# Two causal attentions: the second and fourth diagonal key tile of a block in one step

### Which function is being tuned?

```python
# branch A: 8 heads of 64; index scores choose the keys of each query
index = jnp.where(causal[None], index, NEG)
_, idx = lax.top_k(index, topk)
valid = idx <= q_pos[None, :, None]
sc = jnp.einsum('bqhd,bqkhd->bhqk', qb, k_sel).astype(jnp.float32) * scale
sc = jnp.where(valid[:, None], sc, NEG)
p = jax.nn.softmax(sc, axis=-1).astype(v.dtype)
o_a = jnp.einsum('bhqk,bqkhd->bqhd', p, v_sel)

# branch B: 8 heads, query and key of 96, value of 64
sc = jnp.einsum('bqhd,bkhd->bhqk', qb, k).astype(jnp.float32) * scale
sc = jnp.where((key_pos[None, :] <= q_pos[:, None])[None, None], sc, NEG)
p = jax.nn.softmax(sc, axis=-1).astype(v.dtype)
o_b = jnp.einsum('bhqk,bkhd->bqhd', p, v)
```

### What does the change do?

Steps now carry a tuple of key tiles. In each block the tiles 4c+1 (384 columns per head) and 4c+3 (128 columns) form one step: the fourth tile's scores go to the columns 0 to 127 of the banks, which the second tile leaves free, and one exponential runs over all 512 columns of both heads. Tile 4c+2 follows as the last step of the block. Masks and value products are still made for each tile. An attention has 144 steps. Functions not shown in the diff are unchanged.

```diff
--- before.py
+++ after.py
@@ -1016,10 +1016,11 @@
             def dve_attention():
                 for n in range(N + LAG + 1):
                     if n < N and masked[n]:
-                        mask, lo, hi = mask_of(steps[n])
                         dve.wait_ge(at_p.s, b_p + n + 1)
-                        dve.tensor_tensor(out=pT[n % NP][:, :, lo:hi], in0=pT[n % NP][:, :, lo:hi],
-                                          in1=mask.unsqueeze(1).to_broadcast([128, 2, hi - lo]), op=ALU.mult).then_inc(at_m.s, 1)
+                        for mask, lo, hi in mask_of(steps[n]):
+                            inst = dve.tensor_tensor(out=pT[n % NP][:, :, lo:hi], in0=pT[n % NP][:, :, lo:hi],
+                                                     in1=mask.unsqueeze(1).to_broadcast([128, 2, hi - lo]), op=ALU.mult)
+                        inst.then_inc(at_m.s, 1)
                     m = n - LAG - 1
                     if m >= 0 and m == last[block_of[m]]:
                         k = block_of[m]
@@ -1061,45 +1062,51 @@
             return {"pe": pe_attention(), "act": act_attention(), "dve": dve_attention()}, leave
 
 
-        pair_steps = [(c, b, j) for c in range(4) for b in range(4) for j in range(4 * c + 4)]
+        pair_steps = [(c, b, js) for c in range(4) for b in range(4) for js in [(j,) for j in range(4 * c + 1)] + [(4 * c + 1, 4 * c + 3), (4 * c + 2,)]]
+
+        def causal_pieces(step):
+            c, b, js = step
+            for j in js:
+                lo = max(j - 4 * c, 0) * 128
+                yield j, lo, 0 if j > js[0] else lo, 512 - lo
 
         def causal_span(step):
-            c, b, j = step
-            return max(j - 4 * c, 0) * 128, 512
+            c, b, js = step
+            return 0 if len(js) == 2 else max(js[0] - 4 * c, 0) * 128, 512
 
         def pair_scores(qT_of, kT_of, diagonal=False):
 
             def score_pass(step, ps):
-                c, b, j = step
-                lo, hi = causal_span(step)
-                bias = diagonal and j >= 4 * c
-                for h in range(2):
-                    inst = pe.matmul(ps[:, h, lo:hi], lhsT=kT_of(2 * b + h)[:, j * 128:(j + 1) * 128], rhs=qT_of(2 * b + h)[:, c * 512 + lo:c * 512 + hi],
-                                     start=True, stop=not bias, skip_group_check=True)
-                if bias:
+                c, b, js = step
+                for j, lo, at, n in causal_pieces(step):
+                    bias = diagonal and j >= 4 * c
                     for h in range(2):
-                        inst = pe.matmul(ps[:, h, lo:lo + 128], lhsT=cbig[:, :], rhs=identb[:, :], start=False, stop=True, skip_group_check=True)
+                        inst = pe.matmul(ps[:, h, at:at + n], lhsT=kT_of(2 * b + h)[:, j * 128:(j + 1) * 128], rhs=qT_of(2 * b + h)[:, c * 512 + lo:(c + 1) * 512],
+                                         start=True, stop=not bias, skip_group_check=True)
+                    if bias:
+                        for h in range(2):
+                            inst = pe.matmul(ps[:, h, at:at + 128], lhsT=cbig[:, :], rhs=identb[:, :], start=False, stop=True, skip_group_check=True)
                 return inst
             return score_pass
 
         def crossed_values(vals):
 
             def value_pass(step, po, p_, start, stop):
-                c, b, j = step
-                lo, hi = causal_span(step)
-                for h in range(2):
-                    inst = pe.matmul(po[:, h, lo:hi], lhsT=vals[:, j, b, 64 * h:64 * h + 128], rhs=p_[:, h, lo:hi], start=start, stop=stop, skip_group_check=True)
+                b = step[1]
+                for j, lo, at, n in causal_pieces(step):
+                    for h in range(2):
+                        inst = pe.matmul(po[:, h, lo:512], lhsT=vals[:, j, b, 64 * h:64 * h + 128], rhs=p_[:, h, at:at + n], start=start, stop=stop, skip_group_check=True)
                 return inst
             return value_pass
 
         def pair_values(vals):
             def value_pass(step, po, p_, start, stop):
-                c, b, j = step
-                lo, hi = causal_span(step)
-                for h in range(2):
-                    pe.matmul(po[h * 64:(h + 1) * 64, 0, lo:hi], lhsT=vals[:, j, 2 * b + h, :], rhs=p_[:, h, lo:hi], start=start, stop=stop, skip_group_check=True)
-                for h in range(2):
-                    inst = pe.matmul(po[h * 64:(h + 1) * 64, 1, lo:hi], lhsT=ones[:, 0:64], rhs=p_[:, h, lo:hi], start=start, stop=stop, skip_group_check=True)
+                b = step[1]
+                for j, lo, at, n in causal_pieces(step):
+                    for h in range(2):
+                        pe.matmul(po[h * 64:(h + 1) * 64, 0, lo:512], lhsT=vals[:, j, 2 * b + h, :], rhs=p_[:, h, at:at + n], start=start, stop=stop, skip_group_check=True)
+                    for h in range(2):
+                        inst = pe.matmul(po[h * 64:(h + 1) * 64, 1, lo:512], lhsT=ones[:, 0:64], rhs=p_[:, h, at:at + n], start=start, stop=stop, skip_group_check=True)
                 return inst
             return value_pass
 
@@ -1501,9 +1508,8 @@
                 part(({"sp": placed(cq_load[0]["sp"], (at(7.5), at(8.5), at(9.5))), "pool": placed(cq_load[0]["pool"], (at(9.5), at(11.5), at(13.5)))}, nothing), None, None))
 
             def mask_A(step):
-                c, b, j = step
-                lo, hi = causal_span(step)
-                return maskT[:, mt_off[c] + j * 512 + lo:mt_off[c] + j * 512 + hi], lo, hi
+                c, b, js = step
+                return [(maskT[:, mt_off[c] + j * 512 + lo:mt_off[c] + (j + 1) * 512], at, at + n) for j, lo, at, n in causal_pieces(step)]
             dve.wait_ge(ix_late.s, 16 * len(sel_order))
             act.wait_ge(ix_late.s, 16 * len(sel_order))
             part_memory = ([keep[:, 512 * k:512 * k + 512].bitcast(BF16).rearrange("p (a t) -> p a t", a=2) for k in range(NP)],
@@ -2020,7 +2026,7 @@
                     run(part(latent_heads_stage(ps_, cqT, wuq, 3, False, qbT, GC_QB, (CQB, SQB), None, None, None)),
                         part(filler_stage(16, [1, 2, 3, 5, 6, 7, 9, 10, 11, 13, 14, 15], 20, 2, lambda k: fw2[k], pairs[3][:, 1, :], [yT[1][:, k // 2, (k % 2) * 1024:(k % 2 + 1) * 1024].bitcast(F32) for k in range(3)])))
             with ExitStack() as pt:
-                run(part(attention_stage(pt, pair_steps, pair_scores(lambda h: qbT[0:96, h, :], lambda h: kbT[0:96, h, :], True), crossed_values(vbu), causal_span, 96 ** -0.5, lambda step: None, yT[1], True, lambda step: step[0] >= 1 and step[:2] != (3, 3), z_ld[0])), part(heads_begin("qm", [pairs[0], pairs[1]], hT, 2.0, [(at_p.s, at_p.b + 159), (at_p.s, at_p.b + 160)]), None, None), part(fetch_stage(0, zb_d[:, :, :], yT[1][:]), -1.0, -0.9), part(fetch_stage(1, zm_d[:, :, :], yT[2][:])))
+                run(part(attention_stage(pt, pair_steps, pair_scores(lambda h: qbT[0:96, h, :], lambda h: kbT[0:96, h, :], True), crossed_values(vbu), causal_span, 96 ** -0.5, lambda step: None, yT[1], True, lambda step: step[0] >= 1 and step[:2] != (3, 3), z_ld[0])), part(heads_begin("qm", [pairs[0], pairs[1]], hT, 2.0, [(at_p.s, at_p.b + len(pair_steps) - 1), (at_p.s, at_p.b + len(pair_steps))]), None, None), part(fetch_stage(0, zb_d[:, :, :], yT[1][:]), -1.0, -0.9), part(fetch_stage(1, zm_d[:, :, :], yT[2][:])))
 
 
         wg = ring(es, "wg", [128, 3, 8, 128], BF16, 2)
```

### What did one profiled run look like?

One profiled execution on the slowest core, in us unless ns is written; L12 is line 12 of the kernel. 1 busy time (PEld: TensorE's weight loads), 2 busy tenths in 40 slices (PEclk: granted clock), 3 DMA queues, 4 the chain that ended last, 5 costly groups with the idle time before them and its releaser, 6 DMA issues.

```text
span 1247.7 us, 23057 instructions; the slowest of 8 cores (1242.6 to 1247.7 us)
## 1 busy us (share of the span) xinstructions
PE 1073.8 (86%) x6422; PEld 482.5 (39%) x6504; DVE 893.1 (72%) x1343; ACT 872.3 (70%) x1405; POOL 351.1 (28%) x633
## 2 busy tenths in 40 slices
PE   2878887999996978889897987778999978999998
PEld 1542333444442432222254544433433433444444
DVE  5768888999998757677747655629876556778743
ACT  3757886999996658899954755688999586443300
POOL 3353333344445751000034266600000100223300
PEclk9988998999997988999989998989999999999999
DMA  8512331144557610000034462130000311666896
GB/s 223 167 37 64 75 69 35 28 109 123 150 146 177 122 41 14 2 1 2 1 71 104 144 182 73 60 135 1 1 1 2 102 35 56 203 190 195 224 310 224
DMA packets 158090, 121.55 MB, mean 97 GB/s; under 512 B 36496, under 2 KB 131856, under 8 KB 157712
## 3 DMA queue, kind: packets, MB, share of 16 engines
q1 hardware_dynamic: 141552, 90.18, 27.5%
q10 hardware_dynamic: 16416, 29.89, 7.0%
HBM read 87.34 MB, written 28.31 MB: 93 GB/s over the span
## 4 chain that ended last, share of the span: by engine, by line
PE 56%; ACT 13%; issue 11%; DVE 10%; DMA 4%; POOL 2%; SPq 1%; PEldq 1%; ACTq 1%; DVEq 0%; PEld 0%; POOLq 0%
PE bank L325 34%; PE bank L1077 7%; PE bank L1091 3%; ACT sb_pT L1010 3%; PE bank L1100 3%; PE bank L1269 2%; ACT sb_keep L1010 2%; PE bank L1255 2%; DMA sb_stg<-w_in 2%; DVE sb_keep L1306 2%; ACT sb_keep L1353 2%; PE bank L1102 2%; POOL sb_wb L274 1%; SPq L295 1%; PE bank L741 1%
## 5 line engine op out<-in xcount | busy, mean ns | idle before, releaser
L325 PE MATMUL bank<-sb_wb,sb_hT 128*128 128x512 bf16 (+2 forms) x1003 | 197.3, 352 | 23.5 <-DVEq L80 7.8
L1407 DVE TENSOR_SCALAR_CACHE_REDUCE sb_keep<-sb_irow,sb_bmid 128x384 bf16<-128x384 f32 (+2 forms) x144 | 169.8, 1246 | 4.9 <-POOL sb_bmid L1370 3.5
L1010 ACT ACTIVATE sb_pT<-bank 128x1024 bf16<-128x1024 f32 (+3 forms) x176 | 151.9, 905 | 16.2 <-PE bank L1081 7.6
L1010 ACT ACTIVATE sb_keep<-bank 128x1024 bf16<-128x1024 f32 (+3 forms) x160 | 134.0, 919 | 13.7 <-PE bank L1077 12.2
L325 PEld LDWEIGHTS bank<-sb_wb,sb_hT 128*128 128x128 bf16 x1024 | 94.8, 102 | 112.6 <-issue 38.9
L1021 DVE TENSOR_TENSOR sb_keep<-sb_keep,sb_maskT 128x1024 bf16<-128x1024 bf16 (+3 forms) x160 | 97.0, 625 | 45.9 <-ACT sb_keep L1010 45.0
L274 POOL TENSOR_TENSOR sb_wb<-sb_stg,sb_gk 128x1024 bf16<-128x1024 f32 (+1 forms) x42 | 78.8, 1882 | 78.1 <-DMA sb_stg<-w_in 38.9
L1077 PE MATMUL bank<-sb_qbT,sb_kbT 96*128 96x512 bf16 (+3 forms) x320 | 87.4, 355 | 14.2 <-ACT sb_pT L1010 12.4
L274 POOL TENSOR_TENSOR sb_wg<-sb_stg,sb_gk 128x1024 bf16<-128x1024 f32 x9 | 17.5, 1947 | 280.7 <-DMA sb_stg<-w_in 178.2
L1289 ACT ACTIVATE sb_keep<-bank 128x1024 bf16<-128x1024 f32 (+3 forms) x86 | 76.8, 917 | 23.6 <-PE bank L1255 22.1
L325 PE MATMUL bank<-sb_yT,sb_wbn 128*128 128x512 bf16 x376 | 88.2, 379 | 0.8 <-PEq L80 0.4
(11 more groups left out here) (263 smaller groups left out, 2096.3 us busy)
## 6 DMA issues: line engine op xcount, KB each, us to landing
sb_stg<-w_in SPq DMA_DIRECT2D x57, 512.0 KB, 5.1
sb_keep<-x SPq DMA_DIRECT2D x16, 512.0 KB, 5.7
ga<-sb_maskT SPq DMA_DIRECT2D x32, 256.0 KB, 2.7
out<-sb_oo ACTq DMA_DIRECT2D x32, 256.0 KB, 5.4
sb_hg<-ga ACTq DMA_DIRECT2D x29, 256.0 KB, 4.1
sb_hr<-gb ACTq DMA_DIRECT2D x25, 256.0 KB, 4.3
sb_stg<-w_br SPq DMA_DIRECT2D x24, 256.0 KB, 4.4
sb_wb<-x SPq DMA_DIRECT2D x17, 256.0 KB, 7.3
```

Source lines behind the costliest of these rows:

```text
L325: inst = pe.matmul(ps_ap, lhsT=lhs_of(kc), rhs=rhs_of(kc), start=(kc == 0), stop=(kc == kch - 1))
L1010: act.activation(out=pT[n % NP][:, :, lo:hi], in_=pairs[n % 2][:, :, lo:hi], func=AF.Exp, scale=float(scale)).then_inc(at_p.s, 1)
L1407: dve.tensor_scalar(out=jv[r][:, 0:(i + 1) * 128], in0=row(i), scalar1=mid[:, c:c + 1], scalar2=0.0, op0=ALU.is_ge, op1=ALU.add, accum_out ...
```

### How fast was the old version?

| | us |
|---|---|
| median of 3 executions | 1254.33 (1252.1 to 1255.6) |
| the profiled execution, its own time | 1248.87 |
| its span, slowest core (cores 1242.6 to 1247.7) | 1247.7 |
| TensorE busy | 1073.8 (86%) |
| VectorE busy | 893.1 (72%) |
| ScalarE busy | 872.3 (70%) |
| exponentials of A (L1010), starting 464.1 to 621.8 | 134.0 |
| exponentials of B and of the third attention (L1010), starting 814.4 to 1036.5 | 151.9 |
| ScalarE busy in 580 to 623 (A) | 40.92 of 43 |
| TensorE busy in the same stretch | 38.90 of 43 |
| ScalarE busy in 920 to 960 (B) | 37.83 of 40 |
| TensorE busy in the same stretch | 38.09 of 40 |

### What did the forecast say?

ScalarE's exponentials were taken to set the pace in both attentions, which lie on the chain of waits. One step fewer per block saves 8 us in A and 5 in B, 13 us together: 1241.3 us, range 1235 to 1250 us.

### What happened to the run time?

Faster: a run takes 0.86% less time than it did.

The kernel takes 1242.48 us (median of 4, 1239.32 to 1245.71) against 1254.18 us before, a ratio of 0.9914 (95% interval 0.9888 to 0.994): 11.7 us less. The profiled execution took 1241.12 us, its cores 1230.7 to 1239.4 us. Where executions of a kernel had the cores of one die at a lower granted clock and took longer, its median is that of the others.

The account below looks back on a forecast made before the run.

Parts of the forecast that it names:

- That ScalarE sets the pace in A and a full exponential costs 0.90 us more: Late blocks of attention A: ScalarE busy nearly all the time; a further 128x1024 exponential costs about 0.90 us.
- About 0.65 us per block in A, less in the short first blocks, 8 us in all: End of each block in attention A: 10.56 us becomes 9.9 us, about 0.65 us saved; 8 us over A.
- 0.6 us per block in B, 5 us in all: End of block in attention B: 0.6 us saved in each of 12 blocks, 5 to 7 us, say 5.
- That the four blocks of eight tiles in B gain nothing: Attention B: VectorE's reciprocals and products, some 8.8 us, outlast the blocks of eight tiles, so those four gain nothing.
- The sum, 13 us and 1241.3 us: Whole kernel: 8 us from A and 5 us from B all reach the end, giving 1241.3 us.
- That the longer turn of the joined step makes ScalarE wait 0.6 us, the case for slower: Before the joined step, ScalarE waits 0.6 us per block; 32 blocks at 0.2 us net loss, 1261 us; slower 0.04.

### Why the prediction came out right in its total and wrong in its parts

**Main cause.** Joining the second and fourth diagonal tile takes one step out of each of 32 blocks, and with it one turn of TensorE that ScalarE could not cover. Before, TensorE worked without a gap at the end of a block; in A the step of 128 columns held 0.38 us of exponential but 0.72 us of TensorE's time, 0.56 us of it value products of a full tile three steps back. With the exponential of the joined step made as two instructions again the kernel kept the whole gain (ratio 0.9903, against 0.9914 for the change), so it is not the number of exponentials: one more costs 0.04 to 0.06 us. With only the order of the tiles changed the kernel took 1.0018 of the time before. That what went with the step was TensorE's work, and not the hand-over of the banks, is read from its missing gap; no run made the value products alone shorter.

**That ScalarE sets the pace in A and a full exponential costs 0.90 us more: right.** It is 0.90 to 0.92 us from start to start before and after.

**About 0.65 us per block in A, less in the short first blocks, 8 us in all: the first about right, the second wrong.** From its first exponential to that of the next block (median of the cores) a block of sixteen tiles took 15.20 us and takes 14.62 to 14.79 us, but the short ones gain more: one of eight tiles took 8.30 us and takes 7.39 us. Four blocks together gained 1.8 us at sixteen tiles (60.3 to 58.5 us), 2.7 at twelve (46.6 to 43.9), 3.2 at eight (33.2 to 30.0) and 2.4 at four (16.2 to 13.8). A fell from 156.3 to 145.7 us, 10.6 us. The reason in a block of eight tiles, from the timeline of TensorE and ScalarE before (core 2):

```profile
499.21 0.41 PE L1100 MATMUL bank<-sb_keep,sb_qiT 128*64 128x512 bf16 x2 [0.37 <-DVE sb_keep L1021]
499.43 0.41 PE L1102 MATMUL bank<-sb_keep,sb_ones 128*64 128x512 bf16 x2
499.77 0.39 PE L1077 MATMUL bank<-sb_irow 64*128 64x512 bf16 x2
...
500.32 1.02 ACT L1010 ACTIVATE sb_keep<-bank 128x1024 bf16<-128x1024 f32 x1 [0.93 <-PE bank L1077]
```

In a block of eight tiles the scaling of the block before (two products on VectorE, 0.7 us each) comes behind the mask of the fifth tile, the first on the diagonal; in a block of sixteen it falls on full tiles and is made up for before the diagonal. So here VectorE's masks are late, TensorE waits 0.37 us for one inside the turn of the shortest step, and ScalarE waits 0.93 us. The same place after, ScalarE of core 2:

```profile
499.07 2.45 ACT L1010 ACTIVATE sb_keep<-bank 128x1024 bf16<-128x1024 f32 x3
501.72 2.95 ACT L1010 ACTIVATE sb_keep<-bank 128x1024 bf16<-128x1024 f32 x3 [0.20 <-PE bank L1084]
```

The turn in which TensorE waited for the mask no longer stands between ScalarE and its next scores. The step that failed here was to take the block of sixteen tiles for the best case without looking at a short one.

**0.6 us per block in B, 5 us in all: the mechanism right, the size not.** B fell from 157.3 to 154.6 us, 2.7 us; with the change in B alone it stood at 154.4 us and the kernel gained 1.1 us, within noise. A block of sixteen tiles gains 14.92 - 14.59 = 0.33 us, and twelve times that is 4.0 us. Two cores of eight gained 4.3 us, six less, and on these the granted clock was low in a costlier place (below). The step that failed is the term of 0.6 us per block, put at nearly A's figure. The short step's turn was there in B too, 955.97 - 955.32 = 0.65 us against 0.38 us of exponential, and TensorE had no gap (kernel before, core 0):

```profile
955.32 0.28 PE L1077 MATMUL bank<-sb_qbT,sb_kbT 96*128 96x128 bf16 x2
955.43 0.28 PE L1081 MATMUL bank<-sb_identb,sb_cbig 128*128 128x128 bf16 x2
955.54 0.59 PE L1091 MATMUL bank<-sb_pT,sb_vbu 128*128 128x512 bf16 x2
955.97 0.60 PE L1077 MATMUL bank<-sb_qbT,sb_kbT 96*128 96x512 bf16 x2
```

What is left at the end of a block is the hand-over of the banks, and it is longer in B (kernel after, core 0, ScalarE and TensorE):

```profile
940.13 1.51 ACT L1010 ACTIVATE sb_pT<-bank 128x1024 bf16<-128x1024 f32 x2
...
941.29 0.59 PE L1084 MATMUL bank<-sb_qbT,sb_kbT 96*128 96x512 bf16 x2
...
942.04 1.02 ACT L1010 ACTIVATE sb_pT<-bank 128x1024 bf16<-128x1024 f32 x1 [0.40 <-PE bank L1084]
```

The joined exponential starts at 940.13 and lasts 1.02 us. Then come 0.14 us until TensorE starts the next scores, 0.59 us for the two score products and 0.16 us until ScalarE starts: 0.89 us, of which the one exponential between them, of 128x512 and 0.6 us, covers only a part, and 0.40 us stay idle. In A the two score products end 0.39 us after the first starts, and 0.20 us stay idle. Keys and queries have 64 rows in A, 96 in B: A's two heads lie on different halves of the partitions and their products start within 0.01 us of each other, B's start 0.22 us apart. The Trainium skill says under "TensorE: Matmul & The Clock Gate", "Why this matters for your kernels", that products with few rows run concurrently when each lies in its own group of rows; the 0.39 against 0.59 us agree. The same sum also gives the pace of B's full steps: 1.02 + 0.89 = 1.91 us for two, and the starts of full exponentials in B lie 0.92 and 0.99 us apart in turn, where A has 0.90 to 0.92. So the likely limit of B's gain is the round trip of two pairs of banks. That is read from the traces; no run gave B a third pair or shorter score products, and it was not tested. The rival, that the diagonal additions limit B's gain, was: without them in both kernels a block of sixteen tiles was 0.26 to 0.29 us shorter, and the change gained 0.36 us, hardly more than 0.33.

**That the four blocks of eight tiles in B gain nothing: right.** Four blocks took 38.7 us and take 38.3 us; VectorE's two reciprocals of 3.36 us and three products of 0.69 us per block hold them. What was not foreseen: in or behind these blocks TensorE's granted clock drops to its lower level for a stretch, and the place of that stretch goes with what the next blocks cost. Kernel after, core 0: a wait of TensorE for VectorE, and then two stretches with the busy times of the engines and the granted clock after POOL's busy time:

```profile
848.79 0.59 PE L1098 MATMUL bank<-sb_pT,sb_vbu 128*128 128x512 bf16 x2 [1.95 <-DVE sb_et L1043]
```

```profile
850.00:853.00 3.00, 3.00 (x16) 1.76 (x15) 2.99 (x2) 2.05 (x2) 0.00 (x0) 0.52 0.00 0
853.00:856.00 3.00, 2.93 (x16) 1.41 (x15) 3.00 (x1) 2.13 (x3) 0.00 (x0) 0.91 0.00 0
```

Kernel after, core 2, the same wait, the next one, and the stretches between and behind:

```profile
848.80 0.59 PE L1098 MATMUL bank<-sb_pT,sb_vbu 128*128 128x512 bf16 x2 [1.95 <-DVE sb_et L1043]
...
857.73 1.01 PE L1098 MATMUL bank<-sb_pT,sb_vbu 128*128 128x512 bf16 x2 [1.95 <-DVE sb_et L1043]
```

```profile
853.00:856.00 3.00, 2.66 (x14) 1.03 (x12) 3.00 (x1) 2.89 (x4) 0.00 (x0) 1.00 0.00 0
856.00:859.00 3.00, 1.27 (x4) 0.48 (x5) 2.78 (x5) 0.95 (x2) 0.00 (x0) 0.72 0.00 0
859.00:862.00 3.00, 3.00 (x11) 1.19 (x10) 2.99 (x2) 1.79 (x2) 0.00 (x0) 0.71 0.00 0
```

```profile
859.75 1.02 ACT L1010 ACTIVATE sb_pT<-bank 128x1024 bf16<-128x1024 f32 x1 [2.79 <-PE bank L1084]
```

On core 0 the granted clock is at its lower level, 1.2 GHz, while VectorE still holds the blocks of eight tiles, and it is back at 2.4 GHz before the blocks of twelve; these took 42.0 us. On core 2 it falls only at the second wait, four exponentials into the first block of twelve, and ScalarE waits 2.79 us for scores there; the blocks of twelve tiles took 43.3 us, and 43.3 to 43.5 us on five other cores, against 43.4 us before. So six cores of eight lost 1.3 us of B's gain; the other two ran B in 153.0 us. The three kernels with joined steps in B agree on all 24 profiled cores: the 15 with the low clock at that place took 43.3 to 43.7 us for the blocks of twelve, the 9 with it earlier or not at all 42.0 to 42.2 us. No run moved the clock on purpose, so the cause is argued, and what picks the place is open. The Trainium skill, under "TensorE: Matmul & The Clock Gate", "What's actually happening", has it that "the default state is throttled, and activity releases the throttle". Core 0 agrees: 0.52 was granted behind a wait of 1.95 us, and 0.91 after TensorE had been busy for 3.00 of 3.00 us. But on core 2 the first wait of 1.95 us left the clock at 1.00, so the length of a wait alone does not tell.

**The sum, 13 us and 1241.3 us: 11.7 us and 1242.48 us measured.** The two attentions together gave 10.6 + 2.7 = 13.3 us in the profiles. An error of 2.6 us too little in A and one of 2.3 us too much in B offset each other, so the total says less for the reasoning than it seems. Outside the attentions the profile after took 4.3 us more than the one before, which the prediction put at nothing. With the joined exponential made as two, the attentions gained 13.1 us and the rest did not grow, and that kernel gained 11.9 us; so the 4.3 us are not shown to come from the change. These stretches differ by 1 to 2 us each between profiled runs of any of these kernels (190 to 197 us between A and B on single cores).

**That the longer turn of the joined step makes ScalarE wait 0.6 us, the case for slower: did not happen in A, and was small in B.** In A the joined exponential starts 0.90 us behind the one ahead of it and the next one 0.90 us behind it. In B it starts 1.10 us behind the one before it, 0.1 to 0.2 us late, and the 0.33 us that a block gains is what is left after that.

### What carries over to other kernels?

In a pipeline in which each step also carries the work of an older step, a short step costs the engine that does the old work a full turn; count turns, not columns or instructions, and fold short steps into the unused part of another. Before a gain of one stage is carried over to another, compute its hand-over: end of the reader to start of the writer, the writer's work, start of the reader, against the work that lies between. And look at a short block by itself, since the end of the block before falls on the same steps.

### What was not expected of the hardware?

- A further ScalarE instruction, with the same number of columns in all, cost 0.04 to 0.06 us, although one of 128x256 is listed with 385 ns: its start overlaps the end of the one before (three full ones of 1050 ns take 2.85 us).
- The granted clock fell to half after one wait of 1.95 us of TensorE and not after the same wait on another core, and cores on which it fell some microseconds later took 1.3 us more for the blocks behind it.
